# Fetching two weight chunks with one transfer, in rows of 16384 bytes

## The edit

The chunks are laid out in one DRAM tensor, `stream`, in the order of the plan. Chunks whose slots are neighbours in the ring are fetched in twos: their block in memory is 128 rows of 16384 bytes, the first chunk's 8192 bytes and then the second's, and one transfer writes both slots. With seven slots a round is three pairs and a single; "dt" keeps a transfer of its own. A pair waits until the chunk that lay in its second slot has been used, and raises only the semaphore of its first slot, for which the readers of both chunks wait. The ring's slots lie where they lay, now as slices of one tensor.

```diff
+ROW = 2
+DT_CHUNK = [kind for kind, _ in STREAM].index("dt")
+LOADS = []
+FULL_OF = []
+_n = 0
+while _n < N_CHUNKS:
+    _count = min(ROW, RING - _n % RING, N_CHUNKS - _n)
+    if DT_CHUNK in range(_n, _n + _count):
+        _count = max(DT_CHUNK - _n, 1)
+    LOADS.append((_n, _count))
+    _first = sum(1 for n, _ in LOADS if n % RING == _n % RING)
+    FULL_OF += [(_n % RING, _first)] * _count
+    _n += _count
...
-                def load(n, source):
-                    if n >= RING:
-
-                        sp.wait_ge(used, USED_OF[n - RING])
-                    sp.dma_start(ring[n % RING][:, 0:source.shape[-1]], source).then_inc(full[n % RING], 16)
-
+                def load(n, count):
+
+                    if n + count > RING:
+
+                        sp.wait_ge(used, USED_OF[n + count - 1 - RING])
+                    at, size = n % RING * CHUNK, count * CHUNK
+                    if n == DT_CHUNK:
+                        source, size = dt_weights, dt_weights.shape[-1]
+                    else:
+                        source = stream[n * P * CHUNK:(n + count) * P * CHUNK].rearrange("(p c) -> p c", p=P)
+                    sp.dma_start(ring_all[:, at:at + size], source).then_inc(full[n % RING], 16)
+
+                loads = list(LOADS)
...
-                        for u in range(l.chunks):
-                            load(n + u, weights[l.kind][l.part, u])
+                        while loads and loads[0][0] < n + l.chunks:
+                            load(*loads.pop(0))
...
                 def wait_chunk(n):
-                    pe.wait_ge(full[n % RING], 16 * (n // RING + 1))
+
+                    slot, count = FULL_OF[n]
+                    pe.wait_ge(full[slot], 16 * count)
...
+    stream = np.empty((N_CHUNKS * P, CHUNK), np.float32)
+    for n, count in LOADS:
+        if n != DT_CHUNK:
+            block = stream[n * P:(n + count) * P].reshape(P, count, CHUNK)
+            for u in range(count):
+                kind, at = STREAM[n + u]
+                block[:, u] = weights[kind][at]
```

More of the change, by code:

```diff
@@ L270 @@
     DONE_OF[_side, _i] = _done
+STREAM = []
+for _side, _i in [e for e in PLAN if e[0] in ("light", "heavy")]:
+    if _side == "light":
+        _l = LIGHTS[_i]
+        STREAM += [(_l.kind, (_l.part, _u)) for _u in range(_l.chunks)]
+    elif HEAVIES[_i][0] != "ka":
+        STREAM.append((HEAVIES[_i][0], () if HEAVIES[_i][0] == "dt" else (HEAVIES[_i][1],)))
+assert len(STREAM) == N_CHUNKS
+ROW = 2
[11 more added lines that the diff above has]
+    _n += _count
 GATHERS = [e for e in PLAN if e[0] in ("expert_down", "expert_up")]
@@ L311, in last_light, with program @@
     return max(i for i, l in enumerate(LIGHTS) if l.kind == kind)
-def program(nc, window, vectors, constants, weights, keys, peer_down, peer_up, out):
+def program(nc, window, vectors, constants, dt_weights, stream, keys, peer_down, peer_up, out):
     top = ExitStack()
@@ L408, in place @@
             return nc.alloc_sbuf_tensor_at(name, shape, dt, offset=floor + at)
-        ring = [place(f"ring{i}", [P, CHUNK], 4 * CHUNK * i) for i in range(RING)]
+        ring_all = place("ring", [P, RING * CHUNK], 0)
+        ring = [ring_all[:, CHUNK * i:CHUNK * (i + 1)] for i in range(RING)]
         w_lo = [place(f"w_lo{i}", [P, CHUNK], 4 * CHUNK * i, F32R) for i in range(RING)]
@@ L512, in program @@
         others = len(row_places)
-        row_places += [ring[(N_CHUNKS + i) % RING][:, :] for i in range(RING)] + [tok_rest[:, :]]
+        row_places += [ring[(N_CHUNKS + i) % RING] for i in range(RING)] + [tok_rest[:, :]]
         rows_in = [sem(f"rows_in{i}") for i in range(len(row_places))]
@@ L979, in high @@
                     else:
-                        act.wait_ge(full[n % RING], 16 * (n // RING + 1))
-                        source = ring[n % RING][:, :]
+                        slot, count = FULL_OF[n]
+                        act.wait_ge(full[slot], 16 * count)
+                        source = ring[n % RING]
                     if d >= 2:
@@ L1124, in low @@
                     else:
-                        whole, rest = ring[n % RING][:, :], w_lo[n % RING][:, :]
+                        whole, rest = ring[n % RING], w_lo[n % RING][:, :]
                     v.tensor_tensor(rest, whole, w_hi[d % 2][:, :].bitcast(F32), ALU.subtract).then_inc(lo_done, 1)
@@ L1570 @@
     bm = heavy_layout(cols(COL_BM, GROUPS * P)).reshape(GROUPS, 1, P, CHUNK)
-    stream = {
+    weights = {
         "dt": heavy_layout(cols(COL_DT, SSD_HEADS), SSD_HEADS)[0],
@@ L1601 @@
     shared = {"vectors": vectors, "keys": keys, "peer_down": down, "peer_up": up}
-    shared.update({"w_" + name: a for name, a in stream.items()})
+    shared.update({"w_dt": weights["dt"], "stream": stream.reshape(-1)})
     in_maps = []
@@ L1613 @@
     out = nc.dram_tensor("out", (P, WIDE), F32, kind="ExternalOutput").ap()
-    program(nc, dram["window"], dram["vectors"], dram["constants"], {name: dram["w_" + name] for name in stream},
+    program(nc, dram["window"], dram["vectors"], dram["constants"], dram["w_dt"], dram["stream"],
             dram["keys"], dram["peer_down"], dram["peer_up"], out)
```

## The computation

```python
n = rmsnorm(h, norm_mix_w)
u = n @ w_in                                   # 2048 x 22592 weights
u_a, u_b, u_c, u_g = split(u)
y_a = short_conv_mixer(u_a, conv_a_w) @ w_branch_a
y_b = stick_breaking_attention(u_b) @ w_branch_b
y_c = mamba2_ssd(u_c, ...) @ w_branch_c        # 4096 x 2048
h = h + (g_a * y_a + g_b * y_b + g_c * y_c) @ w_out   # g = sigmoid(u_g)
q = rmsnorm(h, norm_ffn_w) @ peer_w_query      # top 16 of 128 x 128 experts, 8 heads
h = h + sum(gate * gelu(n . peer_down[idx]) * peer_up[idx])
return rmsnorm(h, final_norm_w)
```

## The kernel as it stood

| | before |
|---|---|
| time, median of 3 (lowest to highest) | 1234.16 us (1232.31 to 1234.35) |
| the profiled execution's own time | 1232.94 us |
| its span, slowest core (all cores) | 1231.1 us (1213.5 to 1231.1) |
| PE, DVE, ACT, POOL busy | 80%, 36%, 25%, 6% |
| moved by DMA | 408.50 MB, 56653 packets, mean 332 GB/s |
| chain that ended last | PE 47%, DMA 43%, DVE 4%, ACT 4% |

### Its profile

The page is one execution under the profiler, slowest core; times in us unless marked ns, Lnnn a source line. Parts: engine busy times, 40 slices in busy tenths (PEclk is TensorE's granted clock), DMA queues, the critical chain, the costliest instruction groups (busy, mean ns, idle before and its releaser), DMA issues.

```text
span 1231.1 us, 13748 instructions; the slowest of 8 cores (1213.5 to 1231.1 us)
## 1 busy us (share of the span) xinstructions
PE 990.8 (80%) x5672; PEld 540.5 (44%) x5672; DVE 448.0 (36%) x786; ACT 304.3 (25%) x388; POOL 71.9 (6%) x79
## 2 busy tenths in 40 slices
PE   4698999979999999898999999776666764655554
PEld 2374646536666666656766667321112321110110
DVE  3233323322545454544455556220000034643332
ACT  3323212222534343434143524110000041000000
POOL 0000000000000000000000000000000024332310
PEclk9788998988889989989889998865555585665556
DMA  9999999999999999999999999999999999999996
GB/s 291 343 324 340 339 338 338 345 329 308 341 326 338 339 340 330 340 329 319 316 338 326 342 343 339 338 343 342 342 342 339 337 332 329 341 345 326 339 342 237
DMA packets 56653, 408.50 MB, mean 332 GB/s; under 512 B 6288, under 2 KB 6288, under 8 KB 7312
## 3 DMA queue, kind: packets, MB, share of 16 engines
q1 hardware_dynamic: 47088, 339.50, 81.4%
q0 software_dynamic: 9216, 67.11, 16.1%
q10 hardware_dynamic: 288, 1.03, 0.3%
HBM read 407.35 MB, written 0.26 MB: 331 GB/s over the span
## 4 chain that ended last, share of the span: by engine, by line
PE 47%; DMA 43%; DVE 4%; ACT 4%; issue 2%; POOL 0%; SPq 0%; POOLq 0%; DVEq 0%; ACTq 0%
PE heavy_sum L622 26%; PE front L622 17%; DMA ring<-peer_up,expert_u 11%; DMA ring<-w_x 7%; DMA ring<-w_v 7%; DMA ring<-w_brc 6%; DMA ring<-w_out 5%; ACT w_hi L984 3%; PE side L622 3%; DMA ring<-w_brb 3%; DMA ring<-w_query 2%; DMA x_then_values<-window 1%; DVE xc L1358 1%; DVE ring L1500 1%; DVE x_then_values L1107 0%
## 5 line engine op out<-in xcount | busy, mean ns | idle before, releaser
L622 PE MATMUL heavy_sum<-n_parts,w_hi 128*128 128x512 f32 x960 | 259.3, 427 | 44.9 <-ACT w_hi L984 44.9
L622 PEld LDWEIGHTS heavy_sum<-n_parts,w_hi 128*128 128x128 f32 x960 | 195.1, 209 | 94.0 <-issue 53.9
L622 PE MATMUL front<-ring,n_own 128*32 128x512 f32 (+1 forms) x1216 | 201.6, 674 | 15.4 <-DMA ring<-w_q 6.2
L1126 DVE TENSOR_TENSOR w_lo<-ring,w_hi 128x2048 fp32r<-128x2048 f32 x56 | 128.4, 2292 | 145.0 <-ACT w_hi L984 144.1
L984 ACT ACTIVATE w_hi<-ring 128x2048 fp32r<-128x2048 f32 x56 | 106.7, 1906 | 70.2 <-DMA ring<-w_v 46.7
L622 PEld LDWEIGHTS heavy_sum<-n_parts,w_lo 128*128 128x128 f32 x896 | 118.2, 198 | 4.5
L622 PE MATMUL heavy_sum<-n_parts,w_lo 128*128 128x256 f32 x896 | 119.3, 288 | 0.0
L942 ACT ACTIVATE parts<-front 128x512 f32<-128x512 f32 x74 | 43.7, 591 | 279.0 <-PE front L622 279.0
L622 PEld LDWEIGHTS front<-ring,n_own 128*32 128x32 f32 (+1 forms) x1216 | 51.8, 126 | 131.3 <-issue 103.7
L622 PE MATMUL front<-ring,z_and_y 128*32 128x512 f32 x256 | 59.8, 1026 | 31.7 <-DMA ring<-w_brc 31.7
L622 PEld LDWEIGHTS front<-constants_sb,parts 128*128 128x128 f32 x464 | 69.7, 229 | 31.4 <-issue 25.1
(11 more groups left out here) (235 smaller groups left out, 690.6 us busy)
## 6 DMA issues: line engine op xcount, KB each, us to landing
ring<-w_x SPq DMA_DIRECT2D x40, 1024.0 KB, 14.1
ring<-w_z SPq DMA_DIRECT2D x32, 1024.0 KB, 14.2
ring<-w_brc SPq DMA_DIRECT2D x32, 1024.0 KB, 19.4
ring<-w_q SPq DMA_DIRECT2D x16, 1024.0 KB, 18.7
ring<-w_v SPq DMA_DIRECT2D x16, 1024.0 KB, 11.9
ring<-w_k SPq DMA_DIRECT2D x16, 1024.0 KB, 12.3
ring<-w_c SPq DMA_DIRECT2D x16, 1024.0 KB, 12.5
ring<-w_hid SPq DMA_DIRECT2D x16, 1024.0 KB, 13.3
```

Source lines behind the costliest of these rows:

```text
L622: return nc.tensor.matmul(o, l, r, start=start, stop=stop, skip_group_check=True)
L1126: v.tensor_tensor(rest, whole, w_hi[d % 2][:, :].bitcast(F32), ALU.subtract).then_inc(lo_done, 1)
```

## Expected

The prediction took the kernel as bound nearly everywhere by the bytes its DMA engines bring in, with TensorE nearly balanced in the mixed stage. 1234 us plus 4 us for the shorter lead gave 1238 us, range 1216 to 1254 us.

## On the chip

Change in run time: +4.1%.

The kernel after takes 1281.89 us (median of 10, 1279.63 to 1292.75); the kernel before, beside it, 1233.06 us (median of 10). The ratio is 1.0414, with a 95% interval of 1.0386 to 1.0442: 51 us slower by the ratio, 49 us between the medians. The forecast was 1238 us, with 1216 to 1254 us as its range. In some executions the cores of one die have a lower granted clock (about 0.75 in place of 0.82) and take longer; two runs of the experiments are of this kind, one of 1266.05 us with late asking alone, which its ratio leaves out, and one of 1267.08 us with late arrival alone, which its ratio counts.

The account below looks back on a forecast made before the run.

Parts of the forecast that it names:

- Longer rows bring no rate: Weight loads: a limit on bytes, not packets or transfers, so the halved packet count leaves 339 GB/s and gains nothing.
- The strongest way to a faster kernel: Weight queue: if 15 of 341 ns per packet are fixed, 20,000 fewer save 19 us, near 1216 us; faster given 0.33.
- The lead shrinks: Mixed light and dense stage: pairs cut the lead of seven chunks, 21.7 us, to about six or five, costing 4 us.
- the shortfall already in the stage: Mixed stage before the change: DMA's loss against 339 GB/s, estimated at about 12 us, of which a third more was added.
- After 800 us nothing is lost: Light stage after 800 us: TensorE waits for chunks anyway, so the shorter lead costs nothing there.
- The sum: Whole kernel: 1234 + 4 gives 1238 us as likeliest, with 1216 to 1254 us as the range.

Follow-up runs that it names:

- late asking alone: Kernel after, but single 1 MB transfers, each with its own semaphore, issued only when both slots of a pair are free: 1247.27 us, 1.0139 of the kernel before.
- late arrival alone: Kernel after, but single 1 MB transfers, each issued once its own slot is free; readers wait for both chunks: 1253.55 us, 1.0242 of the kernel before.

## Afterwards

### Why the prediction was wrong

The main cause of the outcome: fetching in pairs takes lead away (what is asked for or landed ahead of its use) from a ring of only seven slots, in a stage where TensorE and DMA are nearly balanced (from 600 to 700 us before, TensorE busy 96.83 of 100 us and the DMA engines 0.98 of the time). With the pairing's two waits alone, on transfers and rows of the old size, the kernel took 1275.19 us against 1228.57 us, a ratio of 1.0373, where the whole change gave 1.0414.

- **"Longer rows bring no rate": right.** The prediction took from two unlike streams at one rate, 341 and 344 ns for a packet of some 7 KB, that bytes and not packets set the limit. After the change 27216 packets in place of 47088 took 997 us in place of 1002 us, and the light stage moved 342 GB/s against 339. With the two waits alone, on rows of 8192 bytes, 47088 packets took 999 us (0.780 of 1281.2 us), so the halved count is worth 2 us beside it. The strongest way to a faster kernel, a fixed 15 ns in each packet worth 19 us, thus has almost nothing to show; the 15 ns came from no row. What the limit is, the last section tells: a share of something that two cores use together.
- **"The lead shrinks": the mechanism was right, the term was mis-sized.** The prediction had both parts, that a pair is asked for later and counts as arrived later, and saw that SyncE's waits of 17.5 us were longer than five chunks, 15.5 us. Then it took the shortfall already in the stage, about 12 us, and put a third on it: 4 us. That step failed. On transfers of 1 MB, with only the asking put off until both slots of a pair were free, the kernel lost 1.39%, 17 us of 1228.57; with only the readers held until both chunks had landed 1.8 to 2.4%, 22 to 30 us (30 us with a run of 1267.08 us in it, 22 us without); with both 3.73%, 46 us. That is more than ten times the term, and several times the shortfall that it was scaled from. The shortfall of before showed how rarely seven slots ran out, and says nothing of how often six or five do. On the mean of the eight cores the engines' idle share from 100 to 770 us went from 0.6% to 7.2%, not from 0.6% to 0.8%.
- **"After 800 us nothing is lost": right.** On core 6 the last dense matmul starts 51.2 us later and the span is 53.2 us longer. Where only light chunks are left, TensorE needs less time for a chunk than it takes to arrive, and DMA stays at 1.00.
- **The sum.** 1234 + 4 = 1238 us missed by 44 us, the size of the mis-sized term (46 us against 4), and the range, which ended at 1254 us, was drawn round the small term. The warning was in the prediction itself: a wait of 17.5 us outlasts a lead of 15.5 us, so transfers run dry in places where they had not. The traces bear this out: of the four-microsecond windows from 100 to 772 us, on all eight cores, none before the change has a DMA share under 0.48, while after it 55 are under 0.3 and 23 of them under 0.05.

Why late arrival weighs more than late asking was not isolated. The traces show one place where it does: the idle time of ScalarE ahead of the high parts of dense chunks is, on core 6, 74.0 us before, 86.1 us with only the asking put off, 117.6 us with only the readers held and 142.8 us with both. It may be that every reader of the first chunk waits, while only some late requests leave the engines dry; that is argued and not shown.

The Trainium skill, in "DMA: Bandwidth & Descriptors", section "Rules for kernel authors", advises to coalesce many small transfers into one large transfer, and says that under 64 KB one pays mostly overhead. The transfers here were of 1 MB already and kept the engines busy 0.99 of the time in the light stage, and the trace shows next to no rate to be won there (342 GB/s after, 339 before). What the joining cost lies in the ring's waits.

### What to carry to other kernels

A ring is measured in slots that can be asked for and in chunks that count as arrived one by one. Putting two fetches together coarsens both, and in a ring of seven under nearly balanced engines that cost 3.7% with the transfers left at 1 MB. Before making transfers longer, see whether the engines move more bytes while they are busy; and where the longest wait of the issuing queue (17.5 us here) is longer than the lead that is left (15.5 us), reckon with stalls at such waits, and don't scale the small loss that the old lead allowed. Whether a ring of more slots would carry pairs without loss was not run.

### What the runs showed of the hardware

The 339 GB/s is not the pace of a core's own sixteen engines. In the kernel after, core 6 moves 426 and 418 GB/s from 616 to 624 us, in rows of 16384 bytes, and nothing from 628 to 632 us. Core 7 at that time (each core's windows count from its own start; between 140 and 700 us the rates of neighbours in such windows are most opposed, with correlations of -0.43 to -0.48 in the four pairs, when neither is shifted against the other):

```profile
612.00:616.00 4.00, 4.00 (x52) 3.70 (x52) 2.56 (x7) 0.38 (x1) 0.00 (x0) 1.00 0.21 66
616.00:620.00 4.00, 4.00 (x27) 3.59 (x25) 1.49 (x4) 0.42 (x1) 0.00 (x0) 1.00 0.00 0
...
628.00:632.00 4.00, 4.00 (x23) 3.41 (x22) 0.28 (x2) 0.00 (x0) 0.00 (x0) 1.00 1.06 451
```

Core 7 stands still when core 6 is fast, and when core 6 stands still, from 628 to 632 us, core 7 moves 451 GB/s. Cores 2 and 3 do the same with rows of 8192 bytes, in the kernel with the pairing's two waits on transfers of 1 MB; core 2 first, then core 3:

```profile
628.00:632.00 4.00, 4.00 (x20) 3.33 (x20) 2.56 (x7) 0.42 (x1) 0.00 (x0) 1.00 0.00 0
```

```profile
628.00:632.00 4.00, 4.00 (x20) 2.09 (x17) 2.88 (x4) 0.83 (x2) 0.00 (x0) 1.00 1.01 426
```

A share of 1.06 is more than there can be, so that window must count bytes moved outside it too; at a share of 1.00 its 451 GB/s would be 425, and the other fast windows come to 422 to 431. So with either row a core reaches some 420 to 430 GB/s when its neighbour is idle, and about 340 when both load. The engines' busy share is near 1.00 at 342 and at 426 GB/s alike: a full share says that packets are under way, not that the engines are at their own limit. It also means that a core's stall is not wholly lost to the pair, since the other one is served faster meanwhile.

The Trainium skill, in "HBM Reference", section "Specifications (TRN2)", says that the two cores of a domain share its bandwidth, that one streaming alone measures about 425 GB/s and each of two about 358. The trace agrees on the core alone, with some 420 to 430 GB/s in four-microsecond windows; with both loading it has 339 to 342 in long windows, some 5% less than the page's figure.
